# Layer ends: the gated product written back to its PSUM bank, alpha x added from there in two halves

### What does this kernel compute?

```
y      = (mixer(h) * silu(g)) @ w_out            # 128 tokens x 1024 per tile
x      = layer_norm(ALPHA * x + gt * y, ln_g, ln_b)
h_next = x * (1 + sc) + sh                       # input of the next layer
```

### Which lines change?

Both gate products are written back to the PSUM bank from which they are read, and raise a new signal `v_gp`. Then alpha x is added in two halves of 512 columns, each with x from SBUF and the gated product from PSUM, in place in x; it is these that raise `v_y`, so that a bank is given back to TensorE after them. Each `bn_stats` waits for its half. The scratch `t1` is no longer used in the layer ends, and the wait for `v_ln(l, t - 2, 0)`, which guarded it, is gone.

```diff
             for ti, t in enumerate(out_tiles(l)):
                 xb, cond = ti % 2, 1 if t < 2 else 0
                 x_ = xa[ti % 3]
-                if ti >= 2:
-                    dve.wait_ge(v_ln, l, t - 2, 0)
                 for nh in range(2):
-                    cs = slice(nh * 512, (nh + 1) * 512)
+                    py = ps[2 * xb + nh][:, :]
                     dve.wait_ge(p_y, l, t, nh)
-                    e.tensor_tensor(out=t1[:, xb, cs], in0=ps[2 * xb + nh][:, :], in1=gtb[:, cond, cs], op=ALU.mult).then_inc(*v_y(l, t, nh))
+                    e.tensor_tensor(out=py, in0=py, in1=gtb[:, cond, nh * 512:(nh + 1) * 512], op=ALU.mult).then_inc(*v_gp(l, t, nh))
                 dve.wait_ge(d_xt[ti % 3], l, t)
-                dve.wait_ge(v_y, l, t, 1)
-                e.scalar_tensor_tensor(out=x_, in0=x_, scalar=float(ALPHA), in1=t1[:, xb, 0:D], op0=ALU.mult, op1=ALU.add).then_inc(*v_ln(l, t, 0))
-                dve.wait_ge(v_ln, l, t, 0)
                 for nh in range(2):
+                    xs_ = x_[:, nh * 512:(nh + 1) * 512]
+                    dve.wait_ge(v_gp, l, t, nh)
+                    e.scalar_tensor_tensor(out=xs_, in0=xs_, scalar=float(ALPHA), in1=ps[2 * xb + nh][:, :], op0=ALU.mult, op1=ALU.add).then_inc(*v_y(l, t, nh))
+                for nh in range(2):
+                    dve.wait_ge(v_y, l, t, nh)
                     e.bn_stats(out=bst[:, xb, nh, :], in_=x_[:, nh * 512:(nh + 1) * 512]).then_inc(*v_ln(l, t, 1 + nh))
                 dve.wait_ge(v_ln, l, t, 2)
```

More of the change, by code:

```diff
@@ L498, in build @@
         sig("v_" + n) for n in ("id", "cond", "col", "sc1", "hT", "la", "att", "d", "z", "rs", "ub"))
-    v_k, v_g, v_m, v_mp, v_rd, v_o, v_y, v_ln = (sig("v_" + n) for n in ("k", "g", "m", "mp", "rd", "o", "y", "ln"))
+    v_k, v_g, v_m, v_mp, v_rd, v_o, v_gp, v_y, v_ln = (sig("v_" + n) for n in ("k", "g", "m", "mp", "rd", "o", "gp", "y", "ln"))
     g_ones, g_w1, g_low, g_rope, g_fix, g_qm, g_km, g_m, g_g, g_u, g_pad, g_x = (
```

### What did one profiled run look like?

The page is one execution under the profiler, slowest core; times in us unless marked ns, Lnnn a source line. Parts: engine busy times, 40 slices in busy tenths (PEclk is TensorE's granted clock), DMA queues, the critical chain, the costliest instruction groups (busy, mean ns, idle before and its releaser), DMA issues.

```text
span 2685.8 us, 61412 instructions; the slowest of 8 cores (2646.7 to 2685.8 us)
## 1 busy us (share of the span) xinstructions
PE 2070.6 (77%) x19536; PEld 1421.0 (53%) x19536; DVE 1642.4 (61%) x3620; ACT 1464.5 (55%) x3202; POOL 1027.5 (38%) x963
## 2 busy tenths in 40 slices
PE   6868788768788888886767787886677888888674
PEld 5546566534455655565435565665444555556531
DVE  2345556559556666665793455565695566667566
ACT  3446566634456666665444465666344566667532
POOL 1236565658311101111674355656573111111148
PEclk9888888878899999996888888988798999999787
DMA  9544453444589999988744435435445899999954
GB/s 295 131 104 78 107 105 80 99 125 165 146 143 171 175 167 168 165 146 131 177 157 124 107 75 113 103 81 100 131 161 148 150 155 162 146 159 162 143 146 156
DMA packets 631226, 373.11 MB, mean 139 GB/s; under 512 B 563136, under 2 KB 563456, under 8 KB 630912
## 3 DMA queue, kind: packets, MB, share of 16 engines
q1 hardware_dynamic: 606480, 326.96, 55.2%
q0 software_dynamic: 22848, 37.96, 9.6%
q10 hardware_dynamic: 1584, 4.29, 0.5%
HBM read 219.32 MB, written 36.70 MB: 95 GB/s over the span
## 4 chain that ended last, share of the span: by engine, by line
PE 28%; DMA 21%; DVE 16%; issue 14%; SPq 9%; POOL 6%; ACT 5%; DVEq 1%; ACTq 0%; POOLq 0%
DMA arena<-arena 15%; SPq L1625 5%; PE psum L585 5%; PE psum L681 4%; PE psum L673 3%; PE psum L592 3%; DMA xt<-xt 2%; DVE xt L1290 2%; DVE bst L1293 2%; PE psum L759 2%; ACT arena L978 2%; DVE t L1255 2%; PE psum L786 2%; POOL xt L1371 2%; PE psum L741 2%
## 5 line engine op out<-in xcount | busy, mean ns | idle before, releaser
L978 ACT ACTIVATE arena<-t,nm 128x832 bf16<-128x832 f32 (+1 forms) x544 | 512.8, 943 | 376.2 <-DVE nm L1250 160.2
L1250 DVE CUSTOM_DVE_ANT_0 t<-psum,arena 128x832 f32<-128x832 f32 x416 | 390.0, 974 | 195.7 <-PE psum L741 165.8
L1512 POOL TENSOR_TENSOR arena<-arena 128x512 bf16<-128x512 f32 (+1 forms) x72 | 86.9, 1206 | 1007.1 <-DVE arena L1226 974.6
L759 PE MATMUL psum<-arena 128*128 128x64 bf16 (+1 forms) x3520 | 225.8, 199 | 145.4 <-DMA arena<-arena 142.5
L592 PE MATMUL psum<-arena,hT 128*128 128x256 bf16 x2304 | 304.7, 294 | 27.0 <-DVE lnb L1113 22.6
L786 PE MATMUL psum<-arena,UT 128*128 128x512 bf16 x1120 | 266.2, 398 | 46.2 <-DMA UT<-arena 22.4
L759 PEld LDWEIGHTS psum<-arena 128*128 128x128 bf16 (+1 forms) x3520 | 175.2, 100 | 225.3 <-issue 183.0
L681 PE MATMUL psum<-arena,hT 128*128 128x128 bf16 x4480 | 294.3, 228 | 0.0
L681 PEld LDWEIGHTS psum<-arena,hT 128*128 128x128 bf16 x4480 | 271.6, 103 | 26.6 <-issue 17.0
L673 PE MATMUL psum<-hT,arena 128*128 128x512 bf16 (+1 forms) x1216 | 283.5, 384 | 0.2 <-ACT arena L944 0.2
L592 PEld LDWEIGHTS psum<-arena,hT 128*128 128x128 bf16 x2304 | 237.2, 105 | 80.2 <-issue 34.4
(11 more groups left out here) (133 smaller groups left out, 3657.4 us busy)
## 6 DMA issues: line engine op xcount, KB each, us to landing
adaW<-ada_w SPq DMA_DIRECT2D x81, 512.0 KB, 4.5
xs<-arena SPq DMA_DIRECT2D x54, 512.0 KB, 2.9
arena<-natab SPq DMA_DIRECT2D x32, 640.0 KB, 6.1
xt<-xs SPq DMA_DIRECT2D x35, 512.0 KB, 3.9
lnb<-rope SPq DMA_DIRECT2D x32, 512.0 KB, 5.2
xt<-xt SPq DMA_DIRECT2D x128, 128.0 KB, 3.8
arena<-na_w_in POOLq DMA_DIRECT2D x64, 256.0 KB, 5.8
arena<-arena SPq DMA_TRANSPOSE x624, 4.1
```

Of the source, the lines that this page charges most:

```text
L759: ins = e.matmul(ps[6][:, o:o + 64], lhsT=PT[0:m, 3 * hp + (n - 1) % 3, c * 128:(c + 1) * 128], rhs=V[p % 2][0:m, v, hp * 64:hp * 64 + 64] ...
L978: e.activation(out=E[:, 2 * hp + (n + 1) % 2, 0:cols], in_=Sx[:, hp, 0:cols], func=AF.Exp, scale=-1.0, bias=nm[:, (n + 1) % T, hp:hp + 1], ...
L1250: e.tensor_tensor_reduce(out=Sx[:, hp, c0:c0 + m], in0=S[hp][:, c0:c0 + m], in1=tab[:, 2 * (p % 2) + hp, tc:tc + m], scale=-1.0, scalar=3. ...
```

### What were the times without the change?

| | |
|---|---|
| median of 3 runs | 2687.13 us |
| the profiled execution | 2687.68 us, slowest core 4 with a span of 2685.8 us |
| spans of the 8 cores | 2646.7 to 2685.8 us |
| VectorE busy | 1642.4 us, 61% of the span |
| TensorE matmul busy | 2070.6 us, 77% |
| GpSimd busy | 1027.5 us, 38% |
| the four layer ends on core 4 | about 573 to 692, 1290 to 1420, 1910 to 2030 and 2580 to 2686 us |

### What was predicted before the run?

VectorE was taken to bound the ends of layers 0 to 2, GpSimd layer 3's; 58.3 + 11.8 - 2 = 68 us less gives 2619 us against the median, range 2610 to 2656.

### What happened to the run time?

Run time went down by 2.7%.

The changed kernel took 2615.15 us, the median of 2600.60 to 2622.55, against 2685.73 us for the kernel before measured beside it. The ratio of the means is 0.9729, with a 95% interval from 0.9682 to 0.9776: 73 us or 2.7% faster (70.6 us between the medians). The prediction said 2619 us in a range of 2610 to 2656, with 0.88 for faster.

The account below looks back on a forecast made before the run.

Parts of the forecast that it names:

- The contention: Layer ends: L1290, with two SBUF tensors, and GpSimd each wait for the other's whole instruction; L1290 takes 1.23 or 2.97 us.
- Rival D: VectorE's second pass: one SBUF tensor is enough to be held up by GpSimd; only gaps go, 2672 us, chance 0.03.
- The four passes: VectorE, per tile: four 512-column passes start 0.60 to 0.61 us apart, 2.44 us from first gate to `bn_stats`.
- the 10.4 to 10.7 that was to show the step right: Sign that the forecast is right: a pair of tiles takes 10.4 to 10.7 us.
- Rivals A and B: VectorE's passes: A, end to end, 0.78 us apart, 2656 us, chance 0.08; B, dearer PSUM, 0.68 apart, 2634 us, chance 0.10.
- The write into PSUM: Gates writing back to their PSUM bank: taken as zero cost; bounds 0.01 us per pass and 0.53 us per gate.
- Rival C: Gates: reading and writing one PSUM bank take turns, 0.53 us per gate; 2682 us, chance 0.07.
- Layer 3: Layer 3's end: GpSimd sets the pace at 4.78 us per tile, VectorE falls to 4.32; gain 11.8 us.
- Two microseconds were taken off: Layers 0 to 2: TensorE about level with the new pair, so 0.1 us off for each of 21 steady pairs.
- rival E: TensorE: longer bank waits keep its clock low, matmuls 0.41 us each; 94 us slower, 2781 us, chance 0.04.
- The bank given back later: TensorE's wait for `v_y`: costs nothing on the path; 8.5 us of room remain, over 2 us for the odd tile.
- The loads of x: Ahead of VectorE's second pass: loads arrive in time, a microsecond or two lost to a rare late one.

Follow-up runs that it names:

- the two experiments that take it away without the finer passes: Changed kernel with one whole 1024-column pass from PSUM: ratio 0.9815; kernel before with GpSimd's two passes cut to 64 columns: ratio 0.9760.
- The experiment on L1538: Changed kernel with GpSimd's addition of ln_b (L1538) cut to 64 of 1024 columns in layer 3 only: ratio 0.9679 to the kernel before.

### Why was the prediction right, and where it was off?

**The contention.** The reading of the earlier trace rows held: the spread belonged to the form with two SBUF tensors, and with one tensor from PSUM it is gone (674 to 689 ns). By the prediction's terms the contention alone is worth 109.61 - 54 x 1.225 = 43.5 us in layers 0 to 2, and the two experiments that take it away without the finer passes gave 43.5 and 42.1 in the mean of the cores. Rival D is out.

**The four passes.** They start 0.60 us apart, the lower of the two values named, and a tile's gate-to-`bn_stats` is 2.40 us where 2.44 stood. That is a term sized a little too large: a tile gains 0.32 us undisturbed, not 0.28, and 54 x 0.04 = 2.2 us of the 3.7 us by which layers 0 to 2 gained more (62.0 on core 4, 364.4 to 302.4, against 58.3). The other 1.5 us are not accounted for. The pair came to 10.35 us, just under the 10.4 to 10.7 that was to show the step right. Rivals A and B, passes 0.78 or 0.68 apart, are out.

**The write into PSUM.** Taken at zero, found at 8 ns per gate (690 against 682), inside the bounds of 0.01 us from below and far from the 0.53 us from above. Rival C is out. The rule of the Trainium skill's Perfetto Trace Analysis, "Optimizing Scalar/DVE Operations", which was weighed, does not show here: passes that read PSUM take 679 ns (L1290) and 690 (L1285) after the change and 682 (L1287) before it, and passes that read SBUF alone 680 (L1188) and 686 (L1293); there is no room for 65 ns more.

**Layer 3.** The order was right: GpSimd becomes the last, without gaps. Its tile takes 4.81 us where 4.78 stood, and the end got shorter by 12.7 us where 11.8 stood. GpSimd's own stretch gave 11.3 of them (88.25 to 76.98 us), a little under the forecast; the other 1.4 came ahead of its first instruction, where the sum had no term. The experiment on L1538 shows VectorE behind it with 4.27, where 4.32 stood.

**TensorE.** Two microseconds were taken off because a pair with a granted clock of 0.87 needs 10.52 us of TensorE. They weren't lost. In the whole changed kernel VectorE's gates wait for TensorE eight times, at both halves of each layer's first tile, as often as before (us in total, times, longest):

```profile
DVE psum L1285 <- PE psum L786: 43.1, 8, 12.8
```

So in the other 132 gates the product was there. The granted clock in layer 0's end rose from 0.87 to 0.94, and the transposes, ahead of which TensorE idles until the normalising step, became shorter. The groups of L535 in the whole kernel, first before, then after (busy, mean ns of one, idle ahead and what ended it):

```profile
L535 PE MATMUL psum<-cstb,arena 128*128 128x128 f32 x448 | 77.1, 340 | 87.9 <-ACT arena L1015 86.8 <-ACT hT L992 1.1
```

```profile
L535 PE MATMUL psum<-cstb,arena 128*128 128x128 f32 x448 | 62.1, 291 | 48.2 <-ACT arena L1015 47.2 <-DVE hT L1075 0.6 <-ACT hT L992 0.5
```

The idle time ahead of the transposes fell from 87.9 to 48.2 us and their mean from 340 to 291 ns. The prediction had this as the argument against rival E ("with a shorter pair TensorE stands idle less") but did not carry it into the sum.

**The bank given back later** makes TensorE wait (16.1 us for L1290 in 25 cases on core 4, where it waited 22.3 us for L1287 in 17 cases before), but VectorE's eight waits above show that it costs nothing at the 1.2 us of the change, and the ends show nothing at 1.8 us more, as the prediction had it. In a steady pair of layers 0 to 2 the room named, 8.5 us and "over 2 us", was safe: 4.1 us beyond the change cost nothing there. At that delay the four ends lose 13 us all the same, in the first tiles of a layer and in layer 3, whose room the prediction did not work out. In layer 3 most of the loss goes through the clock. So rival E's mechanism exists, and its price was at most 13 us in place of 94 where it was provoked; the change as made does not reach it.

**The loads of x** cost nothing that shows. L1290 waits 3.4 us for them on core 4 in 7 cases, all in layer 3, where GpSimd sets the pace.

**The sum.** On core 4 the ends gained 62.0 + 12.7 = 74.7 us, in the mean of the cores 73.3, against 70 predicted before TensorE's 2 us. The median fell by 70.6 us in runs of their own, so 2615.15 stands 3.9 us under the 2619 of the forecast, 1.4 of them because the kernel before had a median 1.4 us lower in this comparison. That 2615.15 and 2619 lie so near is in part luck: the four runs of the changed kernel spread over 22 us, and the ends gained some 5 us more than the 68 of the sum. The steps that missed are sizes, the spacing of the passes by 0.01 us and the 2 us taken off for TensorE, and the room of the bank in layer 3 and in a layer's first tiles was not worked out.

### What carries over to other kernels?

Look at the shortest, median and longest duration of each VectorE line before its mean: a line with both tensors in SBUF that is bimodal beside a busy GpSimd, while lines with one tensor from PSUM are flat, loses time to contention that is named in no wait. Leave one of the two tensors in PSUM; don't cut the pass into smaller ones while the contention lasts, since a piece can wait for a whole instruction of the other engine, as each of the two did here. When the contention is gone, ask which engine is next: here GpSimd at once in layer 3, and in the other layers as soon as 0.9 us per pair is taken off VectorE.

### What did the runs show of the hardware that was not expected?

- Cutting a contended pass in two made it longer, from 2.97 to 5.12 us in the tile shown and from 141.95 to 208.1 us in all, and the kernel 39 us slower: GpSimd's next instruction took its turn between the halves.
- A VectorE pass of 512 columns that writes to the PSUM bank it reads takes 690 ns, against 682 with the output in SBUF: the 8 ns are steady (686 to 700 in 140 cases against 674 to 693).
- With VectorE's part of a pair shorter by 2.4 us TensorE's own work became cheaper too: a granted clock of 0.94 in place of 0.87 in layer 0's end, and transposes of 291 ns in place of 340. It also idled less ahead of them; that the one follows from the other is argued, not shown by a run of its own.
- Four microseconds more of delay in giving back a PSUM bank cost nothing in a steady pair of layer 0. In layer 3 TensorE showed the opposite, a granted clock of 0.53 after a wait of 2.68 us, though not after the wait of 2.73 us that came next.
